# Gated recurrence: the sample's state products in one half-precision pass over three bands of rows, and each head's norm finished inside the head loop

## What was changed

The state product of the samples: k and v of the sample tokens are scaled by 16 and split into an fp16 high part and a low part. The parts are laid in three bands of 32 rows, as k high, k high, k low against v high, v low, v high, so that one fp16 product over 96 rows gives the sum of the three partial products. ScalarE makes four of the six bands, VectorE two, and it copies the mask to the two other bands; this comes once, ahead of the loop. The result is scaled back where VectorE adds it to the state.

The norm: the sum of squares of a head is taken with a 128 by 128 matrix of ones, so that it arrives on all 128 partitions, in a bank of its own per head (two in turn). ScalarE takes the root of a head (128 rows) two heads later, VectorE its reciprocal (128 rows) and the product that gives the head's normed output; the fp16 high part of that is made by ScalarE three heads later and the low part by VectorE four heads later, all inside the loop. The 8-row sums, the 8-row root and reciprocal and the eight spreading products after the loop are gone.

```diff
...
         bmask = bg(U * 10 + 4096 + 8192 + TS, NB)
         pmask = bg(U * 10 + 4096 + 8192 + TS + NB, P)
         pp = [bg(U * 9 + 1024 * j, 1024 if j < 2 else 256).rearrange("p (h t) -> p h t", h=HH) for j in range(3)]
-        vb = [bg(U * 8 + 1024 * k, 1024).rearrange("p (b v) -> p b v", b=NB) for k in range(2)]
+        BAND = 3 * TS
+        vb = [bg(U * 8 + 512 * k, 512).bitcast(F16).rearrange("p (b v) -> p b v", b=NB) for k in range(2)]
+        kst, vst = (bg(U * 8 + 1024 + 512 * k, 512).bitcast(F16) for k in range(2))
+        def band(a, k):
+            return a[k * TS:(k + 1) * TS]
         O_ = unit(3)
 
         ssp = [[bg(U * 5 + 1024 * k + 512 * f, 512).bitcast(F16).rearrange("p (b v) -> p b v", b=NB)
...
         qds = bg(U * 5 + 2048, HH * TS).bitcast(F16).rearrange("p (f h t) -> p f h t", f=2, h=HH)
 
         sq = [bg(U * 7 + T * k, T) for k in range(2)]
-        spread_h = bg(U * 7 + 2 * T, HH * P).rearrange("p (h m) -> p h m", h=HH)
+        std_h = [bg(U * 7 + 2 * T + T * k, T) for k in range(2)]
         carry = shared[:, 0:T]
         lbr = sb("lbr", [P, 2, KC])
         lb, oml = (small[:, 8 * k:8 * k + 8] for k in range(2))
         lt = [small[:, 16 + 8 * k:24 + 8 * k] for k in range(4)]
         dec = small[:, 64:64 + 12 * HH].rearrange("p (h c) -> p h c", h=HH)
-        sum_h = small[:, 160:160 + 2 * HH - 1]
-        rstd_h = bg(U * 7 + 2 * T + HH * P, T)[0:HH, :]
         nwv = sb("nwv", [P, 1])
 
         hg_in = sem("hg_in")
...
         hg_sq = sem("hg_sq")
         hg_ssq = sem("hg_ssq")
         hg_rs = sem("hg_rs")
-        hg_ri = sem("hg_rstd")
         hg_gate = sem("hg_gated")
-        hg_bc = sem("hg_rstd_spread")
         hg_h = sem("hg_h")
         hg_x = sem("hg_x")
 
...
                     act.wait_ge(hg_m, 4)
                 nc.scalar.activation(vtok[j][0:w, :], ps[0:w, 0:2, :].rearrange("p b n -> p (b n)"),
                                      ACT.Copy).then_inc(hg_tvc, 1)
-            act.wait_ge(hg_tv, 3)
+            act.wait_ge(hg_tvc, 3)
+            act.wait_ge(hg_tkc, 3)
+            for dst, k, src in ((vst, 0, vtok), (vst, 2, vtok), (kst, 0, ktok), (kst, 1, ktok)):
+                nc.scalar.activation(band(dst, k), src[2][0:TS, :], ACT.Copy, scale=SC).then_inc(hg_tvc, 1)
             act.wait_ge(hg_s, 3)
             act.wait_ge(hg_m, 4)
             nc.scalar.activation(qds[:, 0], h3(QI)[:, :, TP:T], ACT.Copy, scale=SC).then_inc(hg_qh, 1)
...
                 if h >= 2:
                     act.wait_ge(hg_o, h - 1)
                 nc.scalar.activation(ssp[h % 2][0], ss[:, h], ACT.Copy, scale=SC).then_inc(hg_sh, 1)
+            def root(h):
+                if h >= 2:
+                    act.wait_ge(hg_h, h - 1)
+                act.wait_ge(hg_ssq, h + 1)
+                nc.scalar.activation(std_h[h % 2], ps[:, 2 + h % 2, 0:T], ACT.Sqrt, bias=epsc[:, 0:1],
+                                     scale=1.0 / P).then_inc(hg_rs, 1)
+            def out_high(h):
+                act.wait_ge(hg_h, h + 1)
+                high_part(h).then_inc(hs_hi, 1)
             state_hi(0)
             for h in range(HH):
                 if h + 1 < HH:
                     state_hi(h + 1)
+                if h >= 2:
+                    root(h - 2)
                 act.wait_ge(hg_sl, h + 1)
                 for b in range(NB):
                     nc.scalar.activation(ss[:, h, b], ss[:, h, b], ACT.Copy,
...
                 if h >= 2:
                     act.wait_ge(hg_ssq, h - 1)
                 nc.scalar.activation(sq[h % 2], h3(O_)[:, h, :], ACT.Square).then_inc(hg_sq, 1)
+                if h >= 3:
+                    out_high(h - 3)
                 if h == HH - 2:
                     for k in range(2):
                         split_hi(act, "wout", 0, k)
-            act.wait_ge(hg_ssq, HH)
-            nc.scalar.activation(rstd_h, ps[0:HH, 2, 0:T], ACT.Sqrt, bias=epsc[0:HH, 0:1],
-                                 scale=1.0 / P).then_inc(hg_rs, 1)
-            for c in range(KC):
-                act.wait_ge(hg_h, c + 1)
-                high_part(c).then_inc(hs_hi, 1)
+            root(HH - 2)
+            out_high(HH - 3)
+            root(HH - 1)
+            for h in (HH - 2, HH - 1):
+                out_high(h)
             def post(i, k, first):
                 if i * 4 + k >= 2:
                     norm_square(act, 3, i * 4 + k - 2, hg_x)
...
             v.wait_ge(hg_qh, 1)
             vv.scalar_tensor_tensor(out=qds[:, 1], in0=h3(QI)[:, :, TP:T], scalar=SC, in1=qds[:, 0],
                                     op0=ALU.mult, op1=ALU.subtract).then_inc(hg_ql, 1)
-            cnt.add(vv.memset(sum_h, 0.0))
-            cnt.link(vv.tensor_copy(spread_h[0:HH], ident[0:HH, 0:HH, None].to_broadcast([HH, HH, P])))
-            cnt.link(vv.memset(sum_h[:, HH - 1:HH], 1.0))
             for c in range(NCH):
                 kv = ps[:, 2 * (c % 2):2 * (c % 2) + 2, :].rearrange("p b (h v) -> p (b h) v", h=4)
                 v.wait_ge(hg_kv, c + 1)
...
                 v.wait_ge(hg_kvs, h + 1)
                 v.wait_ge(hg_dc, NB * (h + 1))
                 b0 = 4 * (h % 2)
-                tt(ss[:, h], ss[:, h], ps[:, b0:b0 + 2, :].rearrange("p b (c v) -> p (b c) v", c=4),
-                   ALU.add).then_inc(hg_Ss, 1)
+                vv.scalar_tensor_tensor(out=ss[:, h], in0=ps[:, b0:b0 + 2, :].rearrange("p b (c v) -> p (b c) v", c=4),
+                                        scalar=UNSC, in1=ss[:, h], op0=ALU.mult, op1=ALU.add).then_inc(hg_Ss, 1)
                 v.wait_ge(hg_sq, h + 1)
                 o = h3(O_)[:, h, :]
                 vv.scalar_tensor_tensor(out=o, in0=o, scalar=nwv[:, 0:1], in1=h3(GS)[:, h, :], op0=ALU.mult,
                                         op1=ALU.mult).then_inc(hg_gate, 1)
+            def out(h):
+                v.wait_ge(hg_rs, h + 1)
+                cnt.link(vv.reciprocal(std_h[h % 2], std_h[h % 2]))
+                v.wait_ge(hg_gate, h + 1)
+                tt(hT[:, h, :], h3(O_)[:, h, :], std_h[h % 2], ALU.mult).then_inc(hg_h, 1)
+            def out_low(h):
+                v.wait_ge(hs_hi, 3 * KC + h + 1)
+                low_part(h).then_inc(hs_lo, 1)
             state_lo(0)
+            v.wait_ge(hg_tvc, 7)
+            for dst, k, src in ((vst, 1, vtok), (kst, 2, ktok)):
+                vv.scalar_tensor_tensor(out=band(dst, k), in0=src[2][0:TS, :], scalar=SC, in1=band(dst, 0),
+                                        op0=ALU.mult, op1=ALU.subtract).then_inc(hg_tkc, 1)
+            for k in (1, 2):
+                vv.tensor_copy(band(bmask, k), band(bmask, 0)).then_inc(hg_tkc, 1)
             for h in range(HH):
                 if h + 1 < HH:
                     state_lo(h + 1)
                 if h >= 2:
                     v.wait_ge(hg_kvs, h - 1)
-                sh = [TS, NB, P]
-                tt(vb[h % 2][0:TS], vtok[2][0:TS, None, h * P:(h + 1) * P].to_broadcast(sh),
-                   bmask[0:TS, :, None].to_broadcast(sh), ALU.mult).then_inc(hg_vb, 1)
+                if h == 0:
+                    v.wait_ge(hg_tkc, 7)
+                sh = [BAND, NB, P]
+                tt(vb[h % 2][0:BAND], vst[0:BAND, None, h * P:(h + 1) * P].to_broadcast(sh),
+                   bmask[0:BAND, :, None].to_broadcast(sh), ALU.mult).then_inc(hg_vb, 1)
                 if h:
                     finish(h - 1)
+                if h >= 2:
+                    out(h - 2)
+                if h >= 4:
+                    out_low(h - 4)
             for k in range(2):
                 split_lo(v, "wout", 0, k)
+            out(HH - 2)
             finish(HH - 1)
-            v.wait_ge(hg_rs, 1)
-            vv.reciprocal(rstd_h, rstd_h).then_inc(hg_ri, 1)
-            v.wait_ge(hg_gate, HH)
-            for h in range(HH):
-                v.wait_ge(hg_bc, h + 1)
-                tt(hT[:, h, :], h3(O_)[:, h, :], ps[:, 4 + h % 4, 0:T], ALU.mult).then_inc(hg_h, 1)
-                if h:
-                    v.wait_ge(hs_hi, 3 * KC + h)
-                    low_part(h - 1).then_inc(hs_lo, 1)
-            v.wait_ge(hs_hi, 4 * KC)
-            low_part(KC - 1).then_inc(hs_lo, 1)
+            out(HH - 1)
+            for h in range(HH - 4, HH):
+                out_low(h)
 
             def post(i, k, first):
                 block_used(v, "wout", i, k)
...
 
             def square_sums(h):
 
+                if h >= 2:
+                    pe.wait_ge(hg_rs, h - 1)
                 pe.wait_ge(hg_sq, h + 1)
-                mm_(ps[0:HH, 2, 0:T], sum_h[:, HH - 1 - h:2 * HH - 1 - h], sq[h % 2],
-                    start=(h == 0), stop=(h == HH - 1)).then_inc(hg_ssq, 1)
+                mm_(ps[:, 2 + h % 2, 0:T], ones[:, :], sq[h % 2], start=True, stop=True).then_inc(hg_ssq, 1)
             for h in range(HH):
                 if h >= 2:
                     pe.wait_ge(hg_oc, 2 * h - 2)
...
 
                 if h >= 2:
                     pe.wait_ge(hg_Ss, h - 1)
+                if h == 0:
+                    pe.wait_ge(hg_tkc, 5)
```

(11 more changed lines are left out.)

## The computation

```python
def _gla_chunked(q, k, v, logf, S0):
    nb, L, H, DK = q.shape
    C = math.gcd(L, HG_CHUNK)
    NC = L // C

    def to_chunks(t):
        return t.reshape(nb, NC, C, H, t.shape[-1]).transpose(1, 0, 3, 2, 4)

    qc, kc, vc, lc = to_chunks(q), to_chunks(k), to_chunks(v), to_chunks(logf)
    b = jnp.cumsum(lc, axis=3)
    b_last = b[:, :, :, C - 1:C, :]
    b_mid = b[:, :, :, C // 2:C // 2 + 1, :]
    scores = jnp.einsum('nbhtk,nbhsk->nbhts', qc * jnp.exp(b - b_mid), kc * jnp.exp(b_mid - b))
    causal = jnp.tril(jnp.ones((C, C), dtype=bool))
    scores = jnp.where(causal, scores, 0.0)
    o_intra = jnp.einsum('nbhts,nbhsv->nbhtv', scores, vc)
    q_inter = qc * jnp.exp(b)
    kv = jnp.einsum('nbhsk,nbhsv->nbhkv', kc * jnp.exp(b_last - b), vc)
    decay = jnp.exp(b_last[:, :, :, 0, :])

    def step(S, xs):
        qi, dec, kvi = xs
        o = jnp.einsum('bhtk,bhkv->bhtv', qi, S)
        return dec[..., None] * S + kvi, o

    S_last, o_inter = lax.scan(step, S0, (q_inter, decay, kv))
    o = (o_intra + o_inter).transpose(1, 0, 3, 2, 4).reshape(nb, L, H, v.shape[-1])
    return o, S_last

def _hgrn2_mixer(h, S0, w_in, lb, norm_w, w_out):
    nb, L, _ = h.shape
    proj = h @ w_in
    q, fz, iv, g = jnp.split(proj, [HG_FDIM, 2 * HG_FDIM, 2 * HG_FDIM + D_MODEL], axis=-1)
    q = jax.nn.silu(q.astype(F32)).reshape(nb, L, HG_HEADS, HG_DK)
    fz = fz.astype(F32).reshape(nb, L, HG_HEADS, HG_DK)
    lbh = lb.astype(F32).reshape(HG_HEADS, HG_DK)
    logf = jnp.logaddexp(jnp.log(lbh), jnp.log1p(-lbh) + jax.nn.log_sigmoid(fz))
    k = (1.0 - lbh) * jax.nn.sigmoid(-fz)
    v = iv.astype(F32).reshape(nb, L, HG_HEADS, HG_DV)
    o, S_last = _gla_chunked(q, k, v, logf, S0.astype(F32))
    o = o * lax.rsqrt(jnp.mean(o * o, axis=-1, keepdims=True) + RMS_EPS)
    o = o * norm_w.astype(F32) * jax.nn.silu(g.astype(F32).reshape(nb, L, HG_HEADS, HG_DV))
    out = o.reshape(nb, L, D_MODEL).astype(h.dtype) @ w_out
    return out, S_last.astype(S0.dtype)
```

## Baseline

| | before |
|---|---|
| median of 3 runs | 2136.46 us (2136.43 to 2137.95) |
| profiled execution, device time | 2135.13 us |
| its span | 2133.4 us |
| PE busy | 1894.6 us (89%) |
| DVE busy | 1684.3 us (79%) |
| ACT busy | 1269.1 us (59%) |
| POOL busy | 592.2 us (28%) |
| mean granted TensorE clock | 0.927 of full |

### One profiled run, no edit

The page is one execution under the profiler, slowest core; times in us unless marked ns, Lnnn a source line. Parts: engine busy times, 40 slices in busy tenths (PEclk is TensorE's granted clock), DMA queues, the critical chain, the costliest instruction groups (busy, mean ns, idle before and its releaser), DMA issues. The chain is left out here.

```text
span 2133.4 us, 48800 instructions
## 1 busy us (share of the span) xinstructions
PE 1894.6 (89%) x17676; PEld 1617.7 (76%) x17676; DVE 1684.3 (79%) x3237; ACT 1269.1 (59%) x2610; POOL 592.2 (28%) x473
## 2 busy tenths in 40 slices
PE   1253889899999999999988898989999999999998
PEld 0242667788889888888856655778898898888887
DVE  8899568878888888889744545787788897887896
ACT  3542578656565555655689444876565655655654
POOL 6495057500001022223167301783000001221230
PEclk8555999999999999999999857999999999999999
DMA  2000434555555588889854204445555566888894
GB/s 88 26 1 2 134 112 152 171 180 178 175 170 210 185 297 303 302 282 324 280 188 147 70 5 165 135 144 191 169 182 169 182 211 216 296 301 280 310 329 169
DMA packets 107551, 396.32 MB, mean 186 GB/s; under 512 B 12976, under 2 KB 12976, under 8 KB 107056
## 3 DMA queue, kind: packets, MB, share of 16 engines
q1 hardware_dynamic: 88416, 318.37, 42.7%
q0 software_dynamic: 19024, 76.59, 11.5%
HBM read 388.72 MB, written 6.19 MB: 185 GB/s over the span
## 5 line engine op out<-in xcount | busy, mean ns | idle before, releaser
L229 ACT ACTIVATE wsp<-ring 128x512 f16<-128x512 f32 x1200 | 749.5, 629 | 627.0 <-PE ps L292 598.2
L290 PE MATMUL ps<-hs,wsp 128*128 128x256 f16 (+1 forms) x2672 | 739.5, 277 | 40.7 <-POOL wsp L240 28.7
L291 PE MATMUL ps<-hs,wsp 128*128 128x256 f16 (+1 forms) x2672 | 739.4, 277 | 0.0
L292 PE MATMUL ps<-hs,wsp 128*128 128x256 f16 (+1 forms) x2672 | 739.2, 277 | 0.0
L290 PE MATMUL ps<-hT,wsp 128*128 128x256 f16 x2048 | 558.3, 273 | 6.3 <-DVE hT L1791 6.3
L291 PE MATMUL ps<-hT,wsp 128*128 128x256 f16 x2048 | 558.2, 273 | 0.0
L292 PE MATMUL ps<-hT,wsp 128*128 128x256 f16 x2048 | 558.2, 273 | 0.0
L242 DVE SCALAR_TENSOR_TENSOR wsp<-ring,wsp 128x512 f16<-128x512 f32 x560 | 374.3, 689 | 135.3 <-ACT wsp L229 133.4
L249 DVE SCALAR_TENSOR_TENSOR wsp<-ring,wsp 128x1024 f16<-128x1024 f32 x216 | 264.1, 1224 | 103.2 <-ACT wsp L229 98.5
L290 PEld LDWEIGHTS ps<-hs,wsp 128*128 128x128 f16 x2672 | 262.1, 98 | 90.9 <-POOL wsp L240 34.4
L1550 POOL DMA_INDIRECT big<-in_rows,small x64 | 76.2, 1191 | 886.8 <-DVE small L1472 531.1
(11 more groups left out here) (301 smaller groups left out, 2128.8 us busy)
## 6 DMA issues: line engine op xcount, KB each, us to landing
ring<-in_v SPq DMA_DIRECT2D x256, 512.0 KB, 5.8
ring<-in_ub SPq DMA_DIRECT2D x216, 512.0 KB, 3.3
ring<-in_ua SPq DMA_DIRECT2D x40, 512.0 KB, 3.3
ring<-in_wq SPq DMA_DIRECT2D x32, 512.0 KB, 3.3
ring<-in_win SPq DMA_DIRECT2D x32, 512.0 KB, 3.2
ring<-in_glu SPq DMA_DIRECT2D x16, 512.0 KB, 3.6
big<-in_hgs POOLq DMA_DIRECT2D x1, 4096.0 KB, 13.5
ring<-in_wout SPq DMA_DIRECT2D x8, 512.0 KB, 3.3
```

The source lines that it names most:

```text
L229: nc.scalar.activation(wsp[:, k % 2, 0, cols], ring[:, k, cols], ACT.Copy, scale=scale).then_inc(hi_ready, 1)
L290: nc.tensor.matmul(out, w_hi, hi, start=start, stop=False, **kw)
L291: nc.tensor.matmul(out, w_hi, lo, start=False, stop=False, **kw)
L292: return nc.tensor.matmul(out, w_lo, hi, start=False, stop=stop, **kw)
```

## Timing with the edit

Faster: a run takes 1.0% less time than it did.

| | before | after |
|---|---|---|
| median | 2136.44 us (2135.34 to 2137.95, 4 runs) | 2114.64 us (2113.53 to 2115.23, 4 runs) |
| ratio | | 0.9896, 95% interval 0.9880 to 0.9912 |
| span of the profiled execution | 2133.4 us | 2113.4 us |
| mean granted TensorE clock | 0.927 | 0.934 |

The account below looks back on a forecast made before the run. The prediction took TensorE to bound the head loop before and VectorE after; 9.5 (loop) - 2.4 (bands) + 9 (tail) + 2.5 (early matmuls) = 18.6 us gained, so 2118 us, range 2111 to 2125 us.

Parts of the forecast that it names:

- TensorE bounds the loop before: Head loop before the change: TensorE is the limit, busy all 34.00 us of the stretch; one head takes 8.39 us.
- TensorE then needs 5.5 to 6 us a head: Head loop after: TensorE needs about 5.5 to 6 us a head, two 512-column fp16 matmuls estimated at 0.7 us.
- VectorE becomes the limit at 6.8 us a head: Head loop after: VectorE limits at 6.8 us; a head gains 1.6 us, six full periods 9 to 10 us.
- The bands that VectorE makes ahead of the loop: Ahead of the loop: VectorE making two bands costs some 2.4 us, nearly all staying on the path.
- The tail gains 9 us, and 2.5 us by matmuls that start early: After the last state addition: 11.9 us shrinks to about 3, 9 us gained; a dozen early half-clock matmuls gain some 2.5.
- Nothing was counted ahead of the loop: Ahead of the loop: the sum holds no gain, only the 2.4 us cost of VectorE's two bands.
- The way to a slower kernel: Head loop: ScalarE changes function table twice a head, delaying state splits; about 9 us a head, near 2142 us; chance 0.02.

## Looking back

### Why the prediction was right, and where its terms were off

The main cause of the measured gain of 21.8 us (2136.44 to 2114.64 us): the sample state products became short fp16 products, which took TensorE, the engine that bound the head loop, from 8.39 us a head to 5.55 us where the norm stays after the loop, and to 5.15 us of its own work in the full change. Done alone, with the norm left after the loop, this gave 2114.99 us, the whole gain of the full change. Finishing each norm in the loop as well removes another 12.2 us of tail (20.48 to 8.32 us), and pays 10.9 us for it in the loop (45.46 to 56.34 us), because VectorE with its 1.94 us reciprocal per head becomes the limit at 6.55 us.

The forecast was 2118 us, with a gain of 18.6 us as the sum. The direction and the main mechanism hold (TensorE limits before, VectorE after); several terms were off, and the measured gain is 3.2 us larger. The stage runs from VectorE's first copy of transposed k to the first matmul of the ordinary output projection; its tail begins at the end of the last state addition. Each fp32 value is split into a high and a low fp16 part.

- *TensorE bounds the loop before.* Right. With the norm put into the loop and the product left in fp32, VectorE got about 2.85 us more per head and a head took 8.36 us in the mean of four, no more than before.
- *TensorE then needs 5.5 to 6 us a head, with 0.7 us for the two fp16 matmuls and a little more for the wider sums.* Too large: a head that TensorE worked through without a wait took 5.15 us (1230.09 to 1235.24), and the wider sums make a head shorter, not longer (5.55 us with the 8-row sums). The two matmuls take 0.80 us from start to start. Their price was scaled from 6.50 / 32 = 0.20 us for one of 288 columns, and that row mixes both levels of the clock: its matmuls start 0.24 us apart while the granted clock is 0.50 (up to about 1301.4 us) and 0.12 us apart at 1.00. None of this touched the forecast, since VectorE was taken as the limit.
- *VectorE becomes the limit at 6.8 us a head, so a head gains 1.6 us and not 3.* Right in kind, a little large: 6.55 us for heads in which VectorE also makes the low part of an output, 6.18 us (1238.38 to 1244.56) for a head without one. The reciprocal, multiply and low part add 2.72 us from start to start (1254.94 to 1257.66), not 2.85, and there is no wait beside them. With the reciprocals left out of the full change the loop went from 56.34 to 45.48 us, which shows that VectorE was the limit. A gain of nearly 3 us did come with the fp16 products alone, the norm left after the loop: 8.39 - 5.55 = 2.84 us.
- *The bands that VectorE makes ahead of the loop cost 2.4 us, nearly all on the path.* This is the term that failed most. The work took 2.8 us (1220.52 to 1223.36), and the first state product started 6.63 us after the first low part of a state, not 3.78; but the second started 10.82 us after it, where before it took 11.11. Before, VectorE had waited 2.34 and 3.42 us for ScalarE's high parts in the first heads, so there was room for the work. The rows of the third and fourth head's low parts before, and of the fourth's after:

```profile
1224.31 1.22 DVE L2103 SCALAR_TENSOR_TENSOR big<-big 128x1024 f16<-128x1024 f32 x1 [2.34 <-ACT big L1997]
...
1231.64 1.22 DVE L2103 SCALAR_TENSOR_TENSOR big<-big 128x1024 f16<-128x1024 f32 x1 [3.42 <-ACT big L1997]
```

```profile
1232.19 1.23 DVE L2119 SCALAR_TENSOR_TENSOR big<-big 128x1024 f16<-128x1024 f32 x1 [2.60 <-ACT big L2003]
```

  The loop begins at 1218.50 us before and at 1219.27 us after, so the fourth low part comes 13.14 us into it before and 12.92 us after: by then the cost is gone. The next four heads gain 8.1 us (33.54 to 25.47 us), 2.0 us each, and the rest of the loop 1.8 us. Together the loop gained 66.46 - 56.34 = 10.1 us, against 9.5 - 2.4 = 7.1 forecast.
- *The tail gains 9 us, and 2.5 us by matmuls that start early.* Right: 11.5 forecast, 20.40 - 8.32 = 12.1 measured. The last head's reciprocal, product and high part took 3.25 us behind the last state addition (1275.61 to 1278.86), and TensorE did not wait for them: the first 14 matmuls, which don't need that head, take 14 x 0.24 = 3.4 us at the half clock.
- *Nothing was counted ahead of the loop.* Of 1.2 us gained there, 0.8 us is the set-up of the spreading matrix and the mask of ones (1207.96 to 1208.78 us in the trace of before), which is gone. The remaining 0.4 us is not shown to be a gain: in the run without the reciprocals the same code took 20.97 us ahead of the loop, against 20.28 us.
- *The way to a slower kernel, a change of function table twice in each head.* It didn't come. ScalarE's timeline after the change has one load, at the first root, and later roots follow other functions without one:

```profile
1232.17 1.28 ACT L2008 ACT_TABLE_LOAD   x1
1233.47 0.50 ACT L2008 ACTIVATE big<-ps,epsc 128x288 f32<-128x288 f32 x1
...
1241.86 1.04 ACT L2003 ACTIVATE big<-big 128x1024 f16<-128x1024 f32 x1
1242.81 0.48 ACT L2008 ACTIVATE big<-ps,epsc 128x288 f32<-128x288 f32 x1
1243.19 2.43 ACT L2022 ACTIVATE big<-big,small 128x128 f32<-128x128 f32 x8
```

The Trainium skill (ScalarE: Activation LUTs, Table sets: the hidden batching unit) says to batch functions by table set, since only a change of set costs; the trace agrees, copies and squares between the roots bring no load.

The terms as measured are 1.2 + 10.1 + 12.1 = 23.4 us for the stage. Of that the spans of the profiled executions keep 20.0 us (2133.4 to 2113.4), since the start of the stage and the stretch behind it differ by 3.4 us; the medians keep 21.8.

The two parts don't add. Against 2136.96 us, the kernel before as measured beside them, the fp16 products alone gave 22.0 us and the norm in the loop alone 9.5 us, 31.5 together, and the full change 21.8. What is lost is mainly the norm's work, free in a loop that TensorE holds above 8 us a head and not free in one that TensorE would leave at 5.15 to 5.55. Whether the norm in the loop is worth anything on top of the fp16 products stays open: the stage is 87.85 - 84.94 = 2.9 us shorter with it in one profiled execution each, but the medians differ by 0.35 us, and the runs of the fp16 products alone spread over 4.7 us.

### What to carry to other kernels

Work that is moved off a tail into a loop is free only as long as the engine that gets it still takes less time per round than the engine that limits the loop. Work out that room as it is after the rest of the change, not before it. Here VectorE had about 3.8 us of work a head. Below TensorE's time the room was 8.39 - 3.8 = 4.6 us before, but only 5.55 - 3.8 = 1.8 us once the products were short, and 2.85 us went in. A reciprocal took 1.94 us on 8 rows and on 128 alike (the first row is from the kernel before, the second from the one after), so eight heads' reciprocals in one instruction cost an eighth of what they cost head by head.

```profile
1286.28 1.94 DVE L2131 RECIPROCAL big<-big 8x288 f32<-8x288 f32 x1 [0.89 <-ACT big L2018]
```

```profile
1254.94 1.94 DVE L2134 RECIPROCAL big<-big 128x288 f32<-128x288 f32 x1
```

### What the runs showed of the hardware

The granted clock did not follow TensorE's busy share. In the head loop before, TensorE was busy 34.00 of 34 us and was granted 0.50 of the clock (1.2 GHz); with the fp16 products alone it was 24.00 of 24 us at 0.50. (The ends of matmuls are modelled in the profile, so short gaps need not show.) After the full change it was busy 21.17 of 34 us and was granted 0.56, more with less work. The two levels (1.2 and 2.4 GHz) can be seen in TensorE's timeline after the change, in the durations of the same product:

```profile
1235.24 1.01 PE L2258 MATMUL ps<-big 96*128 96x512 f16 x2
...
1240.87 0.59 PE L2258 MATMUL ps<-big 96*128 96x512 f16 x2 [0.61 <-DVE big L2156]
...
1247.06 1.01 PE L2258 MATMUL ps<-big 96*128 96x512 f16 x2 [3.02 <-DVE big L2156]
```

The granted clock went from 0.50 to 1.00 at about 1239.1 us, where the profile shows no idle time of TensorE since 1225.90; before the change, work that the profile shows as unbroken brought no such rise in 34 us. The return to 1.01 us at 1247.06 follows an idle time of 3.02 us. The Trainium skill (TensorE: Matmul & The Clock Gate, Part 1: The HAM clock gate) ties the full clock to a busy engine and the half clock to an idle one. The fall after the idle time agrees; the fp32 loop at 0.50 while the profile shows no idle time at all does not, and there the measurement decides. From 1232.19 us on it cost the full change next to nothing in the loop, since VectorE was the limit there. Before that, VectorE waited 2.60 us behind ScalarE, and ScalarE 2.89 us behind TensorE, so there the half clock can have cost something; no run shows how much. The first 32 matmuls of the output projection begin at 1.2 GHz in both kernels and end at 2.4 GHz (32 matmuls in 6.50 us before and 6.28 after; the granted clock reads 0.50 from 1300 to 1301 us and 1.00 from 1302 us before, 0.50 from 1279 to 1280 us and 1.00 from 1281 us after). The 16 behind them took 2.12 us in both.

The reciprocal of 288 columns takes four times as long as the multiply beside it, 1.94 against 0.46 us. The Trainium skill (VectorE: DVE Perf Modes, First, the fixed hardware budget) says that it runs as an iterative divide with a repeat count of 8; the trace shows the factor of four, and no row here shows the count.
